# Reordering the mixing steps of a two-program hybrid layer, with a third buffer for the attention values

**Profile.** One profiled execution on the slowest core, in us unless ns is written; L12 is line 12 of the kernel. 1 busy time (PEld: TensorE's weight loads), 2 busy tenths in 40 slices (PEclk: granted clock), 3 DMA queues, 4 the chain that ended last, 5 costly groups with the idle time before them and its releaser, 6 DMA issues.

```text
span 1392.3 us, 45108 instructions; the slowest of 8 cores (1385.2 to 1392.3 us)
## 1 busy us (share of the span) xinstructions
PE 1215.0 (87%) x17683; PEld 789.6 (57%) x17683; DVE 701.7 (50%) x1543; ACT 583.6 (42%) x1436; POOL 79.9 (6%) x125
## 2 busy tenths in 40 slices
PE   1478888888998999999999997676789999999998
PEld 0265666666666667767676675443344456465563
DVE  4125666666666466576766767565521222222222
ACT  1264535555345668577685854034431001011110
POOL 1001001011200000000000001100140000000000
PEclk9789899998789999999999998587899999999999
DMA  6935425323111000010000006834595020100201
GB/s 132 160 90 122 88 62 119 92 76 111 63 48 33 18 18 18 18 33 18 18 18 3 3 3 157 135 107 137 123 236 110 31 91 1 61 31 16 76 1 61
DMA packets 33506, 95.31 MB, mean 68 GB/s; under 512 B 4624, under 2 KB 7824, under 8 KB 31632
## 3 DMA queue, kind: packets, MB, share of 16 engines
q0 software_dynamic: 17168, 36.37, 15.4%
q1 hardware_dynamic: 16128, 55.96, 12.2%
HBM read 111.90 MB, written 16.78 MB: 92 GB/s over the span
## 4 chain that ended last, share of the span: by engine, by line
PE 77%; issue 9%; DVE 7%; DMA 3%; ACT 3%; DVEq 0%; POOL 0%; POOLq 0%; ACTq 0%
PE ps L985 18%; PE ps L757 12%; PE ps L995 9%; PE ps L766 5%; PE ps L955 4%; PE ps L841 4%; PE ps L857 3%; PE ps L855 3%; PE ps L810 3%; DMA arena<-w_in 2%; PE ps L915 2%; DVE arena L1342 2%; PE ps L696 1%; ACT arena L1046 1%; DMA arena<-w_ada 1%
## 5 line engine op out<-in xcount | busy, mean ns | idle before, releaser
L985 PE MATMUL ps<-arena 128*128 128x384 bf16 (+1 forms) x1408 | 249.8, 341 | 0.6 <-issue 0.6
L757 PE MATMUL ps<-arena 128*128 128x256 bf16 x1472 | 203.5, 290 | 19.0 <-DMA arena<-w_in 9.2
L985 PEld LDWEIGHTS ps<-arena 128*128 128x128 bf16 x1408 | 138.1, 98 | 111.8 <-issue 2.9
L757 PEld LDWEIGHTS ps<-arena 128*128 128x128 bf16 x1472 | 142.9, 104 | 49.6 <-issue 22.0
L1160 ACT ACTIVATE arena<-ps 128x384 f32<-128x384 f32 (+1 forms) x88 | 45.5, 517 | 293.3 <-PE ps L985 293.3
L1455 DVE TENSOR_TENSOR arena<-arena,ps 128x384 bf16<-128x384 f32 (+1 forms) x88 | 51.7, 587 | 195.2 <-PE ps L985 190.4
L1342 DVE TENSOR_TENSOR arena<-arena,ps 128x512 bf16<-128x512 bf16 x128 | 87.5, 684 | 75.8 <-PE ps L857 75.2
L995 PE MATMUL ps<-arena 128*128 128x512 bf16 x572 | 124.1, 379 | 0.0
L857 PE MATMUL ps<-arena 64*64 64x32 bf16 x2560 | 100.9, 183 | 7.9 <-issue 3.6
L1046 ACT ACTIVATE arena<-ps,arena 128x128 bf16<-128x128 bf16 x256 | 91.5, 482 | 31.9 <-PE ps L743 31.7
L1052 ACT ACTIVATE arena<-ps 128x256 bf16<-128x256 f32 x156 | 58.6, 386 | 104.4 <-PE ps L757 82.0
(11 more groups left out here) (179 smaller groups left out, 1752.9 us busy)
## 6 DMA issues: line engine op xcount, KB each, us to landing
arena<-x SPq DMA_DIRECT2D x45, 512.0 KB, 3.9
arena<-w_ada POOLq DMA_DIRECT2D x12, 1024.0 KB, 11.4
x_rows<-arena SPq DMA_DIRECT2D x13, 512.0 KB, 2.9
arena<-x_rows SPq DMA_DIRECT2D x13, 512.0 KB, 3.2
y<-arena SPq DMA_DIRECT2D x13, 512.0 KB, 2.6
arena<-w_gate POOLq DMA_DIRECT2D x22, 256.0 KB, 12.5
arena<-w_up POOLq DMA_DIRECT2D x22, 256.0 KB, 12.2
arena<-w_down POOLq DMA_DIRECT2D x22, 256.0 KB, 18.5
```

The source lines that it names most:

```text
L757: ins = mm(pt[:, 0:w], win3[:, kc, c0:c0 + 128], hT3[n % 2][:, kc, 0:w], kc == 0, kc == 7)
L985: ins = e.matmul(v3(pt[:, 0:size * 128], size), lhsT=blocks[k][:, kc, :], rhs=oT4[:, t0:t0 + size, kc, :], start=kc == 0, stop=kc == 7)
```

**Starting point.**

- time before, median of 3 runs: 1395.01 us (1392.44 to 1395.14)
- profiled execution, its time: 1393.85 us
- its span, slowest core (core 1, tail program): 1392.3 us, granted clock 0.932
- core 0 (head program): 1385.2 us, granted clock 0.957
- the eight cores: 1385.2 to 1392.3 us
- TensorE (PE) busy on core 1: 1215.0 us, 87%
- VectorE (DVE) busy: 701.7 us, 50%
- ScalarE (ACT) busy: 583.6 us, 42%
- the chain that ended last, by engine: PE 77%, issue 9%, DVE 7%, DMA 3%, ACT 3%

**Task.**

```python
        proj = h @ w_in[l]
        gq, gk, gv, gz, ga, gb, sq, sk, sv = jnp.split(proj, split_points, axis=-1)
        qkv = jax.nn.silu(causal_depthwise_conv(jnp.concatenate([gq, gk, gv], axis=-1), conv_w[l]))
        ...
        o_g = gated_delta_rule_chunked(q_g, k_g, v_g, g, beta).astype(x.dtype)
        o_g = rms_norm(o_g, gdn_norm_w[l]) * jax.nn.silu(heads(gz))
        ...
        o_s = sliding_window_attention(q_s, k_s, v_s, sinks[l])
        mixed = jnp.concatenate([o_g, o_s], axis=-1) @ w_out[l]
        x = x + gate1 * mixed
        h2 = rms_norm(x, norm2_w[l]) * (1.0 + scale2) + shift2
        ffn = (jax.nn.silu(h2 @ w_gate[l]) * (h2 @ w_up[l])) @ w_down[l]
        x = x + gate2 * ffn
```

**Patch.** The place tables of both programs get other numbers. A third pair of columns is filled with numbers of its own, used by slots -5 to 0 (before, those columns repeated the second pair in the head program, and the first pair in the tail program). The output steps `wo`, `bq`, `bx`, `bT`, evenly spaced before, get places one by one. The slots at which the later adaLN columns are computed (`ada`) move. The values of the attention (`vb1`) get three buffers in turn in place of two. No step is added, dropped or resized. Cut diff:

```diff
 PLACE_HEAD = {
...
-    ('osq',): (-0.040, -0.122, -0.040, -0.122), ('p1', 1): (-0.006, -0.289, -0.006, -0.289), ('p1', 2): (0.130, 0.218, 0.130, 0.218),
-    ('p1', 3): (0.365, 0.320, 0.365, 0.320), ('p1', 4): (0.518, 0.594, 0.518, 0.594), ('p1', 5): (0.723, 0.927, 0.723, 0.927), ('p2', 1): (0.099, -0.086, 0.099, -0.086),
-    ('p2', 2): (0.214, 0.261, 0.214, 0.261), ('p2', 3): (0.450, 0.557, 0.450, 0.557), ('p2', 4): (0.667, 0.680, 0.667, 0.680), ('p2', 5): (1.008, 0.970, 1.008, 0.970),
...
+    ('osq',): (-0.081, -0.101, 0.306, -1.037), ('p1', 1): (0.042, -0.240, -0.781, -0.407), ('p1', 2): (0.150, 0.197, 0.349, 0.170),
+    ('p1', 3): (0.359, 0.411, 0.116, 0.453), ('p1', 4): (0.538, 0.591, -0.433, 0.582), ('p1', 5): (0.719, 0.896, -0.237, 0.794),
+    ('p2', 1): (0.096, -0.024, -0.368, -0.097), ('p2', 2): (0.246, 0.263, 0.309, 0.331), ('p2', 3): (0.431, 0.534, 1.196, 0.534),
...
 PLACE_TAIL = {
...
-    ('ored',): (None, None, 0.036, 0.246, None, None), ('osq',): (None, None, -0.040, -0.122, None, None), ('p1', 1): (0.019, -0.093, -0.006, -0.289, 0.019, -0.093),
-    ('p1', 2): (0.285, 0.057, 0.130, 0.218, 0.285, 0.057), ('p1', 3): (0.548, 0.159, 0.365, 0.320, 0.548, 0.159), ('p1', 4): (0.685, 0.202, 0.518, 0.594, 0.685, 0.202),
-    ('p1', 5): (0.836, 0.300, 0.723, 0.927, 0.836, 0.300), ('p2', 1): (0.202, -0.027, 0.099, -0.086, 0.202, -0.027),
-    ('p2', 2): (0.440, 0.148, 0.214, 0.261, 0.440, 0.148), ('p2', 3): (0.649, 0.182, 0.450, 0.557, 0.649, 0.182), ('p2', 4): (0.760, 0.234, 0.667, 0.680, 0.760, 0.234),
-    ('p2', 5): (0.883, 0.536, 1.008, 0.970, 0.883, 0.536), ('pj', 0): (None, None, -0.166, None, None, None), ('pj', 1): (None, None, -0.279, None, None, None),
...
+    ('ored',): (None, None, 0.022, -0.161, None, None), ('osq',): (None, None, -0.016, -0.314, None, None), ('p1', 1): (-0.110, -0.082, -0.002, -0.412, -0.466, -0.309),
+    ('p1', 2): (0.296, 0.008, 0.121, 0.196, 1.053, 0.095), ('p1', 3): (0.513, 0.156, 0.384, 0.348, 0.795, 0.129), ('p1', 4): (0.681, 0.243, 0.519, 0.614, 0.878, 0.208),
+    ('p1', 5): (0.824, 0.352, 0.770, 0.903, 1.003, 0.322), ('p2', 1): (0.236, -0.038, 0.079, -0.159, -0.969, -0.252),
+    ('p2', 2): (0.424, 0.094, 0.220, 0.235, 0.385, 0.104), ('p2', 3): (0.620, 0.174, 0.478, 0.548, 0.835, 0.157), ('p2', 4): (0.760, 0.283, 0.635, 0.736, -0.187, 0.228),
+    ('p2', 5): (0.904, 0.650, 1.160, 0.971, 0.330, 0.580), ('pj', 0): (None, None, 0.290, None, None, None), ('pj', 1): (None, None, -0.202, None, None, None),
...
 OUT_HEAD = {
...
-    "bx": (18.0120, 18.1887, 18.3653, 18.5420, 18.7187, 18.8953, 19.0720, 19.2487, 19.4253, 19.6020, 19.7787, 19.9553, 20.1320, 20.3087, 20.4853, 20.6620, 20.8387, 21.0153, 21.1920),
-    "bT": (18.1357, 18.3124, 18.4890, 18.6657, 18.8424, 19.0190, 19.1957, 19.3724, 19.5490, 19.7257, 19.9024, 20.0790, 20.2557, 20.4324, 20.6090, 20.7857, 20.9624, 21.1390, 21.3157),
...
+    "bx": (18.012, 18.139, 18.352, 18.513, 18.642, 18.842, 18.994, 19.250, 19.280, 19.709, 19.798, 19.991, 20.094, 20.172, 20.293, 20.670, 20.947, 21.015, 21.193),
+    "bT": (18.214, 18.271, 18.482, 18.656, 18.705, 18.970, 19.038, 19.336, 19.493, 19.816, 19.884, 20.136, 20.262, 20.617, 20.667, 21.008, 21.074, 21.108, 21.833),
...
 OUT_TAIL = {
...
-    "bx": (31.0890, 31.3298, 31.5707, 31.8115, 32.0523, 32.2932, 32.5340, 32.7748, 33.0157, 33.2565, 33.4973, 33.7382, 33.9790),
-    "bT": (31.2576, 31.4984, 31.7393, 31.9801, 32.2209, 32.4618, 32.7026, 32.9434, 33.1843, 33.4251, 33.6659, 33.9068, 34.1476),
...
+    "bx": (31.031, 31.319, 31.486, 31.926, 32.117, 32.233, 32.583, 32.661, 33.344, 33.447, 33.553, 33.816, 34.395),
+    "bT": (31.131, 31.436, 31.757, 32.207, 32.226, 32.597, 32.803, 33.057, 33.464, 33.571, 33.910, 34.283, 35.025),
...
-HEAD = Part(0, HEAD_TILES, PLACE_HEAD, OUT_HEAD, {4: 0.30, 5: 0.60, 6: 1.30, 7: 1.60, 8: 2.30, 9: 2.60, 10: 3.30, 11: 3.60}, 8, 8)
-TAIL = Part(HEAD_TILES, SEQ_TILES - HEAD_TILES, PLACE_TAIL, OUT_TAIL, {4: 0.60, 5: 1.60, 6: 2.60, 7: 3.60, 8: 4.60, 9: 5.60, 10: 6.60, 11: 7.60}, 9, 24)
+HEAD = Part(0, HEAD_TILES, PLACE_HEAD, OUT_HEAD, {4: 0.58, 5: 0.79, 6: 1.02, 7: 1.51, 8: 2.11, 9: 2.23, 10: 3.08, 11: 5.01}, 8, 8)
+TAIL = Part(HEAD_TILES, SEQ_TILES - HEAD_TILES, PLACE_TAIL, OUT_TAIL, {4: 0.48, 5: 0.89, 6: 2.57, 7: 3.99, 8: 4.48, 9: 6.42, 10: 6.47, 11: 7.81}, 9, 24)
...
-        vb1 = [alloc(sA, [128, 130], BF16) for i in range(2)]
+        vb1 = [alloc(sA, [128, 130], BF16) for i in range(3)]
...
-                                     vb1[(n + 1 + kb) % 2][:, kvh * 65:(kvh + 1) * 65], kb == kb0, kb == 1)
+                                     vb1[(n + 2 + kb) % 3][:, kvh * 65:(kvh + 1) * 65], kb == kb0, kb == 1)
...
-                    act(vb1[n % 2][:, :].rearrange("p (h d) -> p h d", h=2)[:, :, 0:64], v3(pt[:, 128:256], 2), AF.Copy).then_inc(s_vb1, 1)
+                    act(vb1[n % 3][:, :].rearrange("p (h d) -> p h d", h=2)[:, :, 0:64], v3(pt[:, 128:256], 2), AF.Copy).then_inc(s_vb1, 1)
```

More of the change, by code:

```diff
@@ L727, in pe_program @@
             e.wait_ge(l_const, 16)
-            e.wait_ge(s_init, 13)
+            e.wait_ge(s_init, 14)
             rest_waited = False
@@ L1218, in dve_program @@
             e.memset(Sb[:], 0.0).then_inc(s_init, 1)
-            for i in range(2):
+            for i in range(3):
                 e.memset(vb1[i][:], 1.0).then_inc(s_init, 1)
```

**Estimate beforehand.** TensorE was taken to bound both programs, with only its waits in the mixing part open to change. Shortened waits of 7 + 3 + 8 + 2 = 20 us on either program took 1395 to 1375 us, range 1354 to 1396.

**Effect.** The kernel now needs 3.3% less time.

The new kernel takes 1347.78 us (median of 4, 1344.08 to 1352.77) where the kernel before takes 1394.15 us (median of 4): a ratio of 0.9671 with a 95% interval of 0.9636 to 0.9705, or 46 us less. Lines of the new kernel are numbered one higher than those of before (986 for 985).

A forecast was written before the change was run, and what follows sets the result against it.

The forecast's parts named there:

- The term for the steady part: Tail program's steady mixing: half of 13 us of solve waits back, about 7 us, plus 3 from other short waits.
- the gaps that were said to have become wider: Solve levels, even slots of the first phase: most gaps of 0.011 to 0.032 slots rise to 0.04 to 0.07.
- The term for the end of mixing: Head program: a third of line 963's 24.2 us wait back, 8 us; as much from tail program's idle ends.
- two windows at the end of that program's mixing: Tail program: TensorE idles 20 us in the 50 from 850 on and 16 in the 50 from 950 on.
- The term for the first slots: First slots, now with columns of their own: may give 2 us.
- The third buffer: Third value buffer: adds only one memset and takes away a reuse that no row shows as a wait.
- The way to the other side: Tighter places make new waits in one program's two-buffered or single-bank chains, half of 24.2 us: 1407 us; slower 0.14.

The follow-up runs named there:

- three groups put back singly: New kernel with old places of one group alone: full-slot solve levels 1415.76 us; attention steps, all columns, 1378.76 us; full-slot projection and convolution side 1428.12 us.

**Why the direction was right and the size wrong.**

**The direction.** The prediction said faster, by shorter TensorE waits in the mixing part, with the feed-forward part unchanged. So it came: the feed-forward part takes the same time before and after, 372 us on core 1 and 542 on core 0, and it starts 51 us earlier on core 1 and 42 us earlier on core 0. But the prediction was 1375 us with a range of 1354 to 1396, and the kernel takes 1347.8 us. The gain of 46 us is more than twice the 20 us foreseen, and outside the range.

**The main cause.** Two parts make the whole gain: the new order in the slots where a tile is computed in full (the full slots), and the output steps placed one by one. With these two alone put into the kernel before it took 1345.4 us, a ratio of 0.9641 (0.9618 to 0.9664), against 0.9671 (0.9636 to 0.9705) for the whole change. With the output steps alone put back to even spacing the new kernel took 1372.4 us: 25 us of the 46 are lost without them, because the tail program then ends last (1367 to 1371 us, the head program at 1353 to 1358). The rest, by subtraction, comes from the full slots, on both programs.

**The step that failed.** The prediction added up shortened waits, a share of the largest rows, and so took TensorE's busy time as fixed and the many small waits as nearly nothing. Both gave way. On core 1 the full slots and the end of mixing together lost some 35 us of idle time and 19 us of busy time.

**The term for the steady part was mis-sized.** The prediction took two rows of solve waits, 13 us, and gave back half of them and 3 us more, 10 us in all. Up to the first output step the head program gained 35 us and the tail program 21 (29 us gained after the state-only slots, 8 us lost in them). The idle time of core 1 in the full slots fell from 39.7 to 23.5 us, spread over many lines: solve, attention, projection and state steps. The larger of the two rows, 9.0 us, was also placed wrongly: it lay almost wholly in the tail program's state-only slots, and so did the gaps that were said to have become wider. There the waits of the solve levels for VectorE did not shrink but grew, from 14.9 us (97 to 447 us of core 1 before) to 20.3 us (98 to 455 us, new). The largest row of the kernel before, then the three largest of the new one:

```profile
PE ps L841 <- DVE arena L1342: 9.7, 26, 0.6
```

```profile
PE ps L842 <- DVE arena L1343: 8.1, 21, 0.5
PE ps L842 <- DVE arena L1346: 6.3, 7, 0.9
PE ps L856 <- DVE arena L1334: 5.3, 8, 1.0
```

**Busy time is not fixed work.** Two things hide in it.

First, short waits. The 2560 matmuls of one solve line are drawn at 183 ns each, 468 us, inside 100.9 us of busy time: they overlap about five deep (the profile models where a matmul ends). So a wait shorter than what is left of the matmul before it, up to some 150 ns here, does not show as idle. The Trainium skill, page "TensorE: Matmul & The Clock Gate", section "Single matmul latency", gives (398 + N) / 2.4 ns for one bf16 matmul on the full 128x128 array at full clock, thus 179 ns at N = 32 by estimate. The trace agrees, on a quarter of the array: the 32-column 64x64 matmuls of another solve line have a median of 179 ns. That such covered waits shrank is argued, not shown, but one stretch leaves little else: in the dense part of core 1's full slots the granted clock was 1.00 before and 0.99 after and the matmuls were 6630 and 6662, and yet the busy time fell by 7 us (339.5 to 332.4), beside 13 us of idle time. The last 45 to 50 us of the full slots, where TensorE idled most, gave only 3 us of idle time.

Second, the clock. In the tail program's end of mixing the mean granted clock was 0.84 over 111.5 us, which is about 36 us (twice 0.16 x 111.5) at the lower of the two levels (1.2 GHz), and TensorE was idle for 28% of it; in the new kernel it was 0.94 over 81.3 us, about 10 us at the lower level, with 15% idle. The 208 matmuls of the output projection took 447 ns each before and 402 ns after:

```profile
L955 PE MATMUL ps<-arena 128*128 128x512 bf16 x208 | 58.9, 447 | 0.0
L963 PE MATMUL ps<-arena 128*128 128x128 bf16 x104 | 10.2, 253 | 13.5 <-DVE arena L1176 13.3 <-DVE arena L1401 0.2
```

```profile
L956 PE MATMUL ps<-arena 128*128 128x512 bf16 x208 | 51.1, 402 | 0.2
L964 PE MATMUL ps<-arena 128*128 128x128 bf16 x104 | 8.9, 225 | 5.2 <-DVE arena L1177 2.1 <-ACT arena L1148 1.7 <-DVE arena L1402 0.9
```

These are the rows of core 1 in the end of mixing, before and new: busy us and mean ns of one, then the idle time before them. With the 19 us of idle time went 11 us of busy time. The Trainium skill, page "TensorE: Matmul & The Clock Gate", section "What's actually happening", has the clock at 1.2 GHz when TensorE is idle and at 2.4 GHz when it is busy. The two stretches agree in direction, but the idle share alone does not set the clock: the part with state-only slots had 14% idle in the new kernel too, at a granted clock of 0.86.

The head program shows the same in its full slots. With only the full slots and the output steps changed, TensorE's busy time there went from 424.7 to 401.5 us and its idle time from 44.3 to 32.0. The granted clock rose from 0.94 to 0.97, which is about 30 us fewer at the lower level and can account for up to 15 of the 23 us; part of the rest is that about 100 of its 8466 matmuls now lie behind the first output step. Over the whole program, with 14054 matmuls in both, the busy time fell by 19 us (1226.0 to 1206.6).

**The term for the end of mixing was right in kind, wrong in where.** The prediction gave 8 us to each program for the waits of the transposes for the normalized rows. Those waits did go, from 24.2 to 4.8 us on the head program and from 13.3 to 2.1 us on the tail program. But the head program's end of mixing became only 7 us shorter. Its idle time fell by 9 us (34.9 to 26.2) and not by more, since 4.4 us of waits for ScalarE came in their place, a 3.3 us gap and other short waits before solve steps; and 136 more matmuls now lie in the stretch, at a clock of 0.90 where it had been 0.95. The tail program won 30 us, of which 22 go with the places of the output steps (with these put back, its end of mixing took 103.4 us, with them 81.3, before the change 111.5); the other 8 came with the rest of the new order. The prediction had "as much" for it, though it had counted 36 us of idle time in two windows at the end of that program's mixing. Of the two places the one ahead of the first output step hardly changed (19.5 to 16.2 us idle), and the stretch behind it gave far more than a third: 31.2 to 11.9 us idle, and 11 us of busy time with it.

**The term for the first slots was wrong.** It gave 2 us; without the new columns of the first slots, of the state-only slots and the moved adaLN slots the kernel is no slower (0.9641 against 0.9671), and in its four runs core 1 ended at 1319 to 1337 us in place of 1339 to 1341.

**The third buffer.** The prediction said that it takes away nothing that a row shows as a wait. With two buffers, and one attention step moved by 0.02 slots behind the one that reads the buffer, the ratio was 0.9684 (0.9654 to 0.9715), which cannot be told from the new kernel. That fits, within the 8 us that the two intervals leave open.

**The way to the other side.** The prediction named tighter places that make new waits and 1407 us. In the time of the new kernel this did not happen, though its state-only slots went that way by 8 us. And it is what the table does when a group is moved without its neighbours: with only the solve levels put back in the full slots the kernel took 1415.8 us, and with only the projection and convolution steps put back 1428.1 us. The argument that the gaps between the solve levels had become wider in the table, and that this would shorten the waits, has the wrong mechanism. With the old gaps among the new neighbours the solve levels of core 0 waited 44.9 us; in the kernel before, with the same gaps, 11.4 us.

What stays open: how the full slots' gain divides among solve, attention, projection and state steps. Since the groups cost more singly than the whole gain, the runs cannot divide it. Open too is how much of the busy time went by covered waits and how much by the clock.

**What to carry to other kernels.**

When steps of several chains are interleaved by a table, judge a new table as a whole: what decides is how much other work of every engine lies between a step and the one it waits for, in time, not the distance in the table. That work can cover a wait, as the projection steps do on TensorE, or stand in the way, as other evictions do on VectorE. Estimate such a change from the whole idle time of each stage, on every program that can end last, and expect some busy time to go with it: 19 us beside 35 us of idle time on core 1 here, in part by the clock. And try the parts that were changed along with the main one by leaving them out: here they cost the tail program time and gave nothing.

**What the runs showed that was not expected.**

Old numbers in a new table were worse than the old table: three groups put back singly cost 68, 31 and 80 us, for a change that brings 46 us. One matmul form took 447 ns on average in the end of mixing at a mean granted clock of 0.84 and 402 ns at 0.94, so that of 30 us gained there, 11 were booked as busy time. And with only the solve levels put back, one VectorE instruction (line 1368, 128x256 bf16) took 2.2 and 2.5 us in the two of its 38 executions on core 0 that ran while GpSimd did a tensor-tensor operation (line 654), and about 0.43 us in the others; the 2.5 us stand in the longest of that kernel's solve waits, 3.5 us.
